# Attention shares normalised by a matmul with a diagonal of reciprocal sums, on 8 cores of a Trainium2 chip

## The chip, the cores and the metric

The kernel runs on the 8 cores of one Trainium2 chip. Every core computes one tile of 128 tokens of the output and shares nothing with the others but the memory that they read. The metric is the device time of the slowest core, in microseconds. A profile shows one execution, on the slowest core unless another is named; here that is core 1.

## What is computed

A network of two layers over 1024 tokens of width 1024. The first layer is a gated linear recurrence, the second a sliding-window attention with 16 query heads, 4 key heads, chunks of 64 tokens (own chunk and the one before) and a sink logit per head. Each layer ends in an MLP of width 4096 with a squared ReLU. The part that matters here:

```
p = softmax(concat([s, sink]))[..., :-1]       # s: scores of one query, 128 valid keys
o = einsum('bhgnqk,bnkhd->bnqhgd', p, v)       # then o @ w_o, gate, residual x
h = modulate(rmsnorm(x, norm_mlp), sh2, sc2)   # then the MLP of the second layer
```

## The kernel before

Work is written out by hand per engine, with counting semaphores between them; each engine runs its instructions in the order written. TensorE ("PE" in the profile) does matmuls and turns (a transpose, with the 128x128 identity as the moving operand). VectorE (DVE), ScalarE (ACT) and GpSimd (POOL) do the rest; SyncE (SP) issues the weight loads.

**Attention.** The 16 heads come in four groups of four, a = 0 to 3. For each group:

- TensorE: `att_scores(a)`, 8 small matmuls into two banks.
- VectorE: `maxima(a)` writes scaled and masked scores to `p_b`, 128 queries by 192 keys per head, and their maxima.
- ScalarE: `exps(a)`, four exponentials on `p_b` and one on the sinks.
- VectorE: `sums(a)`, three instructions; the last puts the reciprocal sums in `stat[:, 7, m]`.
- GpSimd (lines 520 to 525): multiplies the 128x768 values of `p_b` by the reciprocal sums, and counts `as_norm`.
- TensorE: `att_turn(a)` waits for `as_norm`, then turns each head's `p_b` in two pieces (keys 0 to 127 into bank 4, keys 128 to 191 into bank 5): 8 turns.
- ScalarE: `turned(a)` copies both banks to `pT0`, `pT1`.
- TensorE: `att_out(a)`, 8 matmuls of shares and values.
- ScalarE: `heads_hi(a)` rounds the result, VectorE: `heads_lo(a)` takes the rest.

The orders in which the engines come to this: TensorE runs `att_scores` 0 to 2, then turn 0, `att_scores(3)`, out 0, turn 1, out 1, turn 2, out 2, turn 3, out 3, then `wide("so")`, the output projection. ScalarE runs exps 0, exps 1, then for each a: exps a+2 stands behind `heads_hi(a)`, that is turned 0, `heads_hi(0)`, exps 2, turned 1, `heads_hi(1)`, exps 3, turned 2, and so on (`exps(a + 1)` is called at the head of step a). VectorE runs maxima 0, then maxima a+1, sums a and one split of weights for each a, and all four `heads_lo` come only behind sums 3. `att_out(2)` waits for `heads_lo(0)` because it writes the same bank.

**Row norm.** After `wide("so")`, VectorE's `stream1(0)` adds the gated result to `xt` (128 tokens by 1024) and sums its squares; ScalarE and GpSimd make the reciprocal root, `stat[:, 4, 0:1]`; VectorE writes `xn1 = xt * stat` (line 1285); TensorE turns the eight 128x128 pieces of `xn1` (line 1706); ScalarE makes `hf1` and `h1` from them; the first MLP matmul of the second layer (`tile_units`, part `m1`) follows piece by piece. The MLP and the final norm are the rest of the kernel.

A helper, `turn`, records all turns under line 1584; matmuls are all under line 1317. In the profile the names lose their numbers: `xn` is `xn1`, `pT` is `pT0` and `pT1`.

Of the kernel before, what the change touches and what calls it, by code (L numbers as in the profile page):

```python
# [17 lines left out]
P = 128  # L18
# [5 lines left out]
HALO = 64  # L24
# [15 lines left out]
KEYS = OWN  # L40
# [92 lines left out]
def build(nc, x_rows_in, xT, weights, ada, cbc_in, cols, consts_in, spans_in, masks_in, fin_in, out):  # L133
    f32, f32r, u8 = mybir.dt.float32, mybir.dt.float32r, mybir.dt.uint8
    ALU, ACT, AX = mybir.AluOpType, mybir.ActivationFunctionType, mybir.AxisListType
    ctx = ExitStack()
    with ctx:
        def sb(name, shape, dt=f32):
            return ctx.enter_context(nc.sbuf_tensor(name, shape, dt))

        def sem(name):
            return ctx.enter_context(nc.semaphore(name))
# [25 lines left out]
        stat = sb("stat", [P, 8, 16])  # L168
# [4 lines left out]
        def in_zone(name, kb, shape, dt=f32):  # L173
            return nc.alloc_sbuf_tensor_at(name, shape, dt, offset=int(z_at + kb * KB))

        def in_h(name, kb, shape, dt=f32):
            return nc.alloc_sbuf_tensor_at(name, shape, dt, offset=int(h_at + kb * KB))
# [52 lines left out]
        p_b = in_h("p_b", 0, [P, AT_HEADS, KEYS])  # L230
# [6 lines left out]
        rows = in_h("rows", 60, [P, D])  # L237
        diag = in_zone("diag", 38, [P, KT, P])
        xt = in_zone("xt", 26, [P, D])
        o_hl1 = in_zone("o_hl1", 0, [P, KT, 2, P], f32r)  # L240
        h1 = in_zone("h1", 0, [P, KT, 2, P], f32r)
        xn1 = in_zone("xn1", 14, [P, D])
# [9 lines left out]
        banks2 = [ctx.enter_context(nc.psum_tensor(f"bank{2 * i}_{2 * i + 1}", [P, 2 * BANK], f32))  # L252
                  for i in range(4)]
        bank = [banks2[i // 2][:, (i % 2) * BANK:(i % 2 + 1) * BANK] for i in range(8)]
# [24 lines left out]
        a_zero, sco_ready, sch_ready, mo_done, mh_done = (sem(n) for n in ("a_zero", "sco_ready", "sch_ready", "mo_done", "mh_done"))  # L279
# [9 lines left out]
        as_ready, as_step, sm_step, as_exp, as_norm = (sem(n) for n in ("as_ready", "as_step", "sm_step", "as_exp", "as_norm"))  # L289
        pt_ready, pt_done, pv_ready, oh_done, ol_done = (  # L290
            sem(n) for n in ("pt_ready", "pt_done", "pv_ready", "oh_done", "ol_done"))
        y_ready, y_step = sem("y_ready"), sem("y_step")
        f_step, fr_done, x1t_ready, h1f_done, h1hi_done, h1_ready = (
            sem(n) for n in ("f_step", "fr_done", "x1t_ready", "h1f_done", "h1hi_done", "h1_ready"))
# [7 lines left out]
        def col(name, i=0, n=1):  # L302
            return vecs[:, COLS[name] + i:COLS[name] + i + n]

        def const(name, a=0, n=P):
            return consts[:, CONSTS[name] + a:CONSTS[name] + a + n]
# [4 lines left out]
        ident, ones = col("ident", 0, P), const("ones")  # L311
# [29 lines left out]
        def wait(eng, s, v):  # L341

            if v > 0:
                eng.wait_ge(s, v)
# [21 lines left out]
        def gate_bank(g, n):  # L366
            return bank[(n + 4 * g) % 8]
# [108 lines left out]
        @block.gpsimd  # L476
        def _(eng):
            eng.memset(ones_m[:, :], 1.0).then_inc(ones_set, 1)
            eng.memset(minus_half[:, :], -0.5).then_inc(set_done, 1)
            eng.memset(eps[:, :], EPS).then_inc(set_done, 1)  # L480

            eng.wait_ge(set_done, 2)
            for j in range(TILES):
                eng.wait_ge(ms_done, j + 1)
                eng.tensor_tensor(stat[:, 2, j:j + 1], stat[:, 1, j:j + 1], minus_half[:, :], ALU.pow).then_inc(rstd_done, 1)

            def own_start():

                eng.wait_ge(kt_done, GROUPS * (TILES - 1))
                eng.wait_ge(s_step, GROUPS * (TILES - 1))  # L490
                eng.memset(a_own[:, :, :], 0.0)
                eng.memset(a_halo[:, :, :], 0.0).then_inc(a_zero, 1)

                eng.wait_ge(o_done, GROUPS)
                eng.wait_ge(o_ready, GROUPS)
                eng.dma_start(x[:, :, :], xT.rearrange("k p n -> p k n")).then_inc(more_in, 16)


            for t in range(ADA_FIRST, ADA_TILES):
                s = ada_slot(t)[0]  # L500
                if t < ADA_FIRST + EARLY_ADA:
                    eng.wait_ge(ada_done, 11)
                    if s >= ADA_SLOTS:
                        eng.wait_ge(lo_done, EARLY_RAW + s - ADA_SLOTS + 1)
                else:
                    before = max(v for v in range(ADA_FIRST, t) if slots[v - ADA_FIRST] == s)
                    eng.wait_ge(ada_done, before + 1)
                eng.dma_start(late_ada_place(t), ada[t]).then_inc(ada_in[s], 16)  # L508
                if t == ADA_FIRST + ADA_SLOTS - 1:
                    eng.wait_ge(table_in, 16 * MASKS_IN)  # L510
                    eng.tensor_copy(masks[:, :], stage[:, :]).then_inc(masks_set, 1)
                if t == ADA_BEFORE + ADA_SLOTS - 1:
                    own_start()

            wait(eng, pa_free, OWN_AT["kv"])
            eng.memset(pT1[HALO:P, :, :], 0.0)
            eng.memset(va[HALO:P, 1, :], 0.0).then_inc(a_zero, 1)
            eng.dma_start(fin[:, :], fin_in).then_inc(more_in, 16)

            eng.wait_ge(a_zero, 2)  # L520
            for a in range(4):
                m = slice(4 * a, 4 * a + 4)
                eng.wait_ge(sm_step, 3 * a + 3)
                eng.tensor_tensor(p_b[:, m, :], p_b[:, m, :], stat[:, 7, m].rearrange("p (s o) -> p s o", o=1)  # L524
                                  .broadcast_to([P, 4, KEYS]), ALU.mult).then_inc(as_norm, 1)

            for i in range(2):
                eng.wait_ge(fms_done, i + 1)
                eng.wait_ge(set_done, 2)
                eng.tensor_tensor(stat[:, 4 + i, 0:1], stat[:, 4 + i, 0:1], minus_half[:, :], ALU.pow).then_inc(fr_done, 1)  # L530
# [351 lines left out]
        def _(eng):  # L882
# [227 lines left out]
            for g in range(GROUPS):  # L1110
                m = slice(4 * g, 4 * g + 4)
                o = o_b[:, m, :].rearrange("p h n -> p (h n)")
# [127 lines left out]
            def sums(a):  # L1240
                m = slice(4 * a, 4 * a + 4)
                at = 3 * a
                eng.wait_ge(as_exp, a + 1)
                eng.tensor_reduce(stat[:, 5, m], p_b[:, m, :], AX.X, ALU.add).then_inc(sm_step, 1)
                eng.wait_ge(sm_step, at + 1)
                eng.tensor_tensor(stat[:, 6, m], stat[:, 5, m], stat[:, 4, m], ALU.add).then_inc(sm_step, 1)
                eng.wait_ge(sm_step, at + 2)
                eng.reciprocal(stat[:, 7, m], stat[:, 6, m]).then_inc(sm_step, 1)

            def heads_lo(a):  # L1250
                eng.wait_ge(oh_done, a + 1)
# [30 lines left out]
            lo_upto(PARTS["m1"] + 1)  # L1282
            eng.wait_ge(fr_done, 1)
            eng.wait_ge(f_step, 1)
            eng.tensor_scalar(xn1[:, :], xt[:, :], stat[:, 4, 0:1], None, ALU.mult).then_inc(f_step, 2)
            lo_upto(PARTS["m1"] + 3)
            for k in range(KT):
                eng.wait_ge(h1f_done, k + 1)
# [26 lines left out]
        def _(eng):  # L1315
            def mm(o, a, b, start, stop, loose=False):
                return eng.matmul(o, a, b, start=start, stop=stop, skip_group_check=loose)  # L1317


            for j in range(TILES):  # L1320
                eng.wait_ge(rdiag_done, j + 1)
                wait(eng, xn_done, j - 3)
                for k in range(KT):
                    ins = mm(banks2[j % 4][:, k * P:(k + 1) * P], x_rows[:, j, k * P:(k + 1) * P], row_diag(j), True, True)
# [17 lines left out]
            for g in range(GROUPS):  # L1342
# [15 lines left out]
                if g == 0:  # L1358

                    eng.wait_ge(xn_done, TILES)  # L1360
                    for k in range(KT):
                        u, at = k // 2, k % 2 * BANK
# [4 lines left out]
                        for n in range(GATES_TOGETHER):  # L1367
# [4 lines left out]
                            ins = mm(gate_bank(g, n), hi, wl, False, k == KT - 1, True)  # L1372
# [79 lines left out]
            for g in range(GROUPS):  # L1452
                for t, b in ((1, 0), (0, 2)):
                    for hh in range(4):
                        hc = slice((4 * g + hh) * P, (4 * g + hh + 1) * P)
                        ins = eng.transpose(bank[b + g][:, hh * P:(hh + 1) * P], k67[:, t, hc], ident)
# [126 lines left out]
            def turn(out, src, m=P):  # L1583
                return eng.transpose(out, src, ident)

            for k in range(KT):
                ins = turn(banks2[3][:, k * P:(k + 1) * P], x[:, k, HALO:OWN])
# [28 lines left out]
            for gq in range(2):  # L1616
# [4 lines left out]
                if gq == 0:  # L1621

                    eng.wait_ge(kv_done, 4)
                    for t in range(2):
                        turn(bank[4][:, t * P:(t + 1) * P], vTa[:, t, 0:P])
                        ins = turn(bank[5][0:HALO, t * P:(t + 1) * P], vTa[:, t, P:OWN])
                    ins.then_inc(vt_ready, 1)
                    gate_row(0)
            for gq in range(2):
                eng.wait_ge(q_out, gq + 1)  # L1630
                for c in range(4):
                    ins = turn(bank[2 + gq][:, c * P:(c + 1) * P], q_b[:, (4 * gq + c) * P:(4 * gq + c + 1) * P])
# [16 lines left out]
            def att_turn(a):  # L1649
                eng.wait_ge(as_norm, a + 1)  # L1650
                if a == 0:
                    eng.wait_ge(va_done, 1)
                wait(eng, pt_done, a)
                for s in range(4):
                    turn(bank[4][:, s * P:(s + 1) * P], p_b[:, 4 * a + s, 0:P])
                    ins = turn(bank[5][0:HALO, s * P:(s + 1) * P], p_b[:, 4 * a + s, P:KEYS])
                ins.then_inc(pt_ready, 1)

            def att_out(a):
# [43 lines left out]
            gate_row(1)  # L1703
            eng.wait_ge(f_step, 3)
            for k in range(KT):
                ins = turn(banks2[1][:, k * P:(k + 1) * P], xn1[:, k * P:(k + 1) * P])
            ins.then_inc(x1t_ready, 1)
            eng.wait_ge(row_done, 2)

# [128 lines left out]
```

## Time and profile before

| | |
|---|---|
| time, median of 3 runs | 753.3 us (752.11 to 753.96) |
| the profiled execution's own time | 752.35 us |
| its span on core 1, the slowest | 750.3 us |
| spans of the eight cores | 739.6 to 750.3 us |
| TensorE busy | 656.5 us, 87% of the span |
| VectorE busy | 560.2 us, 75% |
| ScalarE busy | 387.6 us, 52% |
| GpSimd busy | 74.7 us, 10% |

The span runs from the first to the last instruction of a core. What a change moves is read from the stage in which it stands: attention from about 590 to 619 us on core 1, the row norm from about 631 to 641 us.

### The profile page before, as it was taken

The numbers are of one execution on the slowest core, as the hardware profiler recorded it, in microseconds if no ns is written. First come the engines' busy times: TensorE is split into PE (matmuls) and PEld (weight loads), VectorE is DVE, ScalarE is ACT, GpSimd is POOL, SyncE is SP. The second block draws the span as 40 slices with busy tenths as digits, with TensorE's granted clock in tenths as the row PEclk, the third lists the DMA queues.
The fourth block names the chain that finished last, engine by engine and source line by source line (L and its number), as shares of the span: only waits on it lengthen the run. The fifth ranks groups of instructions, "written<-read, shape, count | busy, mean of one in ns | idle before, by whom it ended". The sixth has DMA issues, their size and how long they took to land.

```text
span 750.3 us, 9817 instructions; the slowest of 8 cores (739.6 to 750.3 us)
## 1 busy us (share of the span) xinstructions
PE 656.5 (87%) x3632; PEld 569.4 (76%) x3632; DVE 560.2 (75%) x918; ACT 387.6 (52%) x593; POOL 74.7 (10%) x124
## 2 busy tenths in 40 slices
PE   5599899995899959998898999999979467999993
PEld 5488577884667859887787999999968355788782
DVE  4795586746878666497686999898866857799793
ACT  3767531222531146842465666655556546887770
POOL 2101012212202210000000000011100230000000
PEclk9799999998899989999998999999989889799997
DMA  8994458878649898111444777899993535699850
GB/s 260 338 324 159 153 180 285 254 246 279 203 142 309 275 313 261 53 58 57 127 129 186 223 227 229 253 291 342 321 354 113 209 128 180 216 321 353 287 213 28
DMA packets 45599, 166.51 MB, mean 222 GB/s; under 512 B 5056, under 2 KB 5184, under 8 KB 45552
## 3 DMA queue, kind: packets, MB, share of 16 engines
q1 hardware_dynamic: 31392, 114.24, 46.2%
q0 software_dynamic: 14160, 51.65, 21.9%
q8 instruction: 29, 0.48, 0.3%
q14 instruction: 18, 0.15, 0.1%
HBM read 165.35 MB, written 0.52 MB: 221 GB/s over the span
## 4 chain that ended last, share of the span: by engine, by line
PE 29%; DMA 23%; DVE 22%; issue 20%; ACT 3%; SPq 1%; POOL 1%; DVEq 0%; ACTq 0%; POOLq 0%
PE bank L1317 29%; DMA ada_raw<-in_ada 14%; DVE ada_raw L897 5%; DVE w_lo L890 4%; DMA ada_h<-in_ada 3%; DMA raw_mlp<-in_weights 2%; DMA raw<-in_ada 2%; DVE e_b L1018 2%; DMA raw<-in_weights 2%; DVE h L419 1%; DVE raw L897 1%; ACT w_hi L545 1%; POOL p_b L524 1%; DVE ada_h L897 1%; SPq L443 1%
## 5 line engine op out<-in xcount | busy, mean ns | idle before, releaser
L1317 PE MATMUL bank<-w_hi,h 128*128 128x512 f32 x640 | 207.5, 406 | 11.8 <-DVE h L419 7.7
L890 DVE TENSOR_TENSOR w_lo<-raw,w_hi 128x1024 fp32r<-128x1024 f32 x108 | 130.2, 1221 | 39.0 <-ACT w_hi L545 37.6
L1317 PEld LDWEIGHTS bank<-w_hi,h 128*128 128x128 f32 x640 | 122.3, 194 | 40.8 <-issue 11.4
L545 ACT ACTIVATE w_hi<-raw 128x1024 fp32r<-128x1024 f32 x108 | 113.5, 1057 | 70.4 <-DMA raw<-in_weights 49.6
L1317 PE MATMUL bank<-w_lo,h 128*128 128x512 f32 x320 | 127.9, 400 | 0.0
L897 DVE CUSTOM_DVE_ANT_0 ada_raw<-ada_raw,cact 128x1024 f32<-128x1024 f32 x81 | 97.9, 1223 | 39.3 <-DMA ada_raw<-in_ada 39.0
L1317 PE MATMUL bank<-hl,w_hi 128*128 128x384 f32 x288 | 89.2, 379 | 7.3 <-DVE hl L1151 7.3
L508 POOL DMA_DIRECT2D ada_raw<-in_ada x78 | 42.0, 539 | 348.4 <-DVE ada_sum L897 348.4
L1317 PE MATMUL bank<-hl,w_lo 128*128 128x192 f32 x288 | 75.1, 261 | 0.0
L1317 PE MATMUL bank<-hid,w_hi 128*128 128x384 f32 x256 | 72.9, 359 | 0.0
L1317 PEld LDWEIGHTS bank<-w_lo,h 128*128 128x128 f32 x320 | 61.7, 193 | 13.9
L1317 PE MATMUL bank<-hid,w_lo 128*128 128x192 f32 x256 | 64.1, 250 | 0.0
L1317 PEld LDWEIGHTS bank<-hl,w_hi 128*128 128x128 f32 x288 | 56.7, 197 | 9.2 <-issue 7.8
L890 DVE TENSOR_TENSOR w_lo<-raw_mlp,w_hi 128x1024 fp32r<-128x1024 f32 x50 | 60.5, 1221 | 3.4 <-ACT w_hi L545 2.5
L545 ACT ACTIVATE w_hi<-raw_mlp 128x1024 fp32r<-128x1024 f32 x50 | 52.6, 1055 | 11.9 <-PE bank L1317 8.6
L1317 PEld LDWEIGHTS bank<-hl,w_lo 128*128 128x128 f32 x288 | 58.1, 202 | 0.0
L656 ACT ACTIVATE t_b<-bank 128x192 f32<-128x192 f32 x68 | 22.6, 332 | 52.2 <-PE bank L1317 52.0
L1317 PEld LDWEIGHTS bank<-hid,w_lo 128*128 128x128 f32 x256 | 48.9, 191 | 0.0
L1317 PEld LDWEIGHTS bank<-hid,w_hi 128*128 128x128 f32 x256 | 48.1, 188 | 0.0
L1317 PE MATMUL bank<-h,w_hi 128*128 128x384 f32 x128 | 39.4, 374 | 8.1 <-DVE qg L1006 8.1
L1317 PE MATMUL bank<-w_hi,hid 128*128 128x512 f32 x128 | 39.7, 391 | 1.5 <-DVE w_lo L890 1.5
L645 ACT ACTIVATE v_ring<-bank 128x512 f32<-128x512 f32 x12 | 7.2, 598 | 62.2 <-PE bank L1317 62.2
(216 smaller groups left out, 1092.7 us busy)
## 6 DMA issues: line engine op xcount, KB each, us to landing
raw<-in_weights SPq DMA_DIRECT2D x108, 512.0 KB, 6.0
ada_raw<-in_ada POOLq DMA_DIRECT2D x78, 512.0 KB, 6.3
raw_mlp<-in_weights SPq DMA_DIRECT2D x50, 512.0 KB, 6.4
raw<-in_ada POOLq DMA_DIRECT2D x18, 512.0 KB, 5.8
ada_raw<-in_weights SPq DMA_DIRECT2D x15, 512.0 KB, 7.4
raw_more<-in_weights SPq DMA_DIRECT2D x10, 512.0 KB, 7.4
x_rows<-in_x SPq DMA_DIRECT2D x8, 512.0 KB, 9.8
ada_h<-in_ada SPq DMA_DIRECT2D x8, 512.0 KB, 18.6
```

The source lines that it names most:

```text
L419: eng.tensor_tensor(h[:, k, 1, :], hf_all[:, k % 2, :], h[:, k, 0, :].bitcast(f32), ALU.subtract)\
L443: eng.dma_start(x_rows[:, j, :], x_rows_in[j]).then_inc(x_in[j], 16)
L508: eng.dma_start(late_ada_place(t), ada[t]).then_inc(ada_in[s], 16)
L524: eng.tensor_tensor(p_b[:, m, :], p_b[:, m, :], stat[:, 7, m].rearrange("p (s o) -> p s o", o=1) .broadcast_to([P, 4, KEYS]), ALU.mult).th ...
L545: eng.activation(w_hi[:, v % SPLIT, :], raw_place(v), ACT.Copy).then_inc(hi_done, 1)
L645: eng.activation(value_tile(n, gc), value_bank(g, n), ACT.Copy).then_inc(v_done, 1)
L656: eng.activation(t_b[:, i % 2, :], product_bank(i)[:, OWN:2 * OWN], ACT.Copy).then_inc(pa_t, 1)
L890: eng.tensor_tensor(w_lo[:, v % SPLIT, :], raw_place(v), w_hi[:, v % SPLIT, :].bitcast(f32), ALU.subtract).then_inc(lo_done, 1)
L897: eng.tensor_tensor_reduce(out=place, in0=place, in1=cact[:, 0, :], scale=1.0, scalar=0.0, op0=ALU.mult, op1=ALU.add, accum_out=ada_sum[:, ...
L1018: ins = eng.tensor_tensor(spans4[:, :, :, side, :], spans4[:, :, :, side, :], src[:, :, :, side, :], ALU.mult)
L1317: return eng.matmul(o, a, b, start=start, stop=stop, skip_group_check=loose)
```

## The change

GpSimd no longer multiplies `p_b`. VectorE instead builds, behind the reciprocals of each group, four diagonal matrices 128x128 with the reciprocal sums on the diagonal (`p_diag`, two sets of four, used in turns), and counts `as_norm`. TensorE turns and scales at once: a matmul with the raw `p_b` as the stationary operand and the diagonal as the moving one takes the place of each turn. In the row norm the 128x1024 product becomes one 128x128 diagonal, and the eight turns of `xn1` become eight matmuls of `xt` with it.

```
+        p_diag = in_zone("p_diag", 8, [P, 2, 4, P])
 (GpSimd)
-            eng.wait_ge(a_zero, 2)
-            for a in range(4):
-                m = slice(4 * a, 4 * a + 4)
-                eng.wait_ge(sm_step, 3 * a + 3)
-                eng.tensor_tensor(p_b[:, m, :], p_b[:, m, :], stat[:, 7, m].rearrange("p (s o) -> p s o", o=1)
-                                  .broadcast_to([P, 4, KEYS]), ALU.mult).then_inc(as_norm, 1)
 (VectorE, end of sums)
+                eng.wait_ge(sm_step, at + 3)
+                wait(eng, pt_ready, a - 1)
+                eng.tensor_tensor(p_diag[:, a % 2, :, :], ident.rearrange("p (o n) -> p o n", o=1).broadcast_to([P, 4, P]),
+                                  stat[:, 7, m].rearrange("p (s o) -> p s o", o=1).broadcast_to([P, 4, P]),
+                                  ALU.mult).then_inc(as_norm, 1)
 (VectorE, row norm)
-            eng.tensor_scalar(xn1[:, :], xt[:, :], stat[:, 4, 0:1], None, ALU.mult).then_inc(f_step, 2)
+            eng.tensor_scalar(p_diag[:, 0, 0, :], ident, stat[:, 4, 0:1], None, ALU.mult).then_inc(f_step, 2)
 (TensorE, att_turn)
-                    turn(bank[4][:, s * P:(s + 1) * P], p_b[:, 4 * a + s, 0:P])
-                    ins = turn(bank[5][0:HALO, s * P:(s + 1) * P], p_b[:, 4 * a + s, P:KEYS])
+                    share = p_diag[:, a % 2, s, :]
+                    mm(bank[4][:, s * P:(s + 1) * P], p_b[:, 4 * a + s, 0:P], share, True, True)
+                    ins = mm(bank[5][0:HALO, s * P:(s + 1) * P], p_b[:, 4 * a + s, P:KEYS], share, True, True)
 (TensorE, row norm)
-                ins = turn(banks2[1][:, k * P:(k + 1) * P], xn1[:, k * P:(k + 1) * P])
+                ins = mm(banks2[1][:, k * P:(k + 1) * P], xt[:, k * P:(k + 1) * P], p_diag[:, 0, 0, :], True, True)
```

## Rows read from the trace of the kernel before

**Rows 1.** The page, its first line.

```profile
span 750.3 us, 9817 instructions; the slowest of 8 cores (739.6 to 750.3 us)
```

**Rows 2.** Cores: span and mean granted clock.

```profile
core 1: 750.3 us, clock 0.942
...
core 5: 748.9 us, clock 0.945
```

**Rows 3.** Waits, 589 to 640 us: total, times, longest.

```profile
PE bank L1584 <- POOL p_b L524: 7.8, 2, 6.5
...
PE bank L1584 <- DVE xn L1285: 4.6, 1, 4.6
```

**Rows 4.** Timeline of GpSimd, core 1: start, duration, instruction, idle before it.

```profile
597.74 2.29 POOL L524 TENSOR_TENSOR p_b<-p_b,stat 128x768 f32<-128x768 f32 x1 [9.24 <-DVE stat L1248]
...
613.80 1.47 POOL L524 TENSOR_TENSOR p_b<-p_b,stat 128x768 f32<-128x768 f32 x1 [2.13 <-DVE stat L1248]
```

**Rows 5.** Timeline of VectorE, core 1.

```profile
597.41 0.18 DVE L1248 RECIPROCAL stat<-stat 128x4 f32<-128x4 f32 x1
...
612.36 0.95 DVE L1244 TENSOR_REDUCE stat<-p_b 128x4 f32<-128x768 f32 x1 [2.01 <-ACT stat L825]
...
613.64 0.72 DVE L1252 TENSOR_TENSOR o_hl<-bank,o_hl 128x256 fp32r<-128x256 f32 x2
```

**Rows 6.** Timeline of TensorE, core 1, attention and row norm.

```profile
600.08 1.97 PE L1584 MATMUL bank<-vecs,p_b 128*128 128x128 f32 x8 [6.54 <-POOL p_b L524]
...
603.56 2.39 PE L1317 MATMUL bank<-pT,va 128*64 128x128 f32 x16
605.88 1.10 PE L1584 MATMUL bank<-vecs,p_b 128*128 128x128 f32 x8
...
614.18 1.55 PE L1317 MATMUL bank<-pT,va 128*64 128x128 f32 x16 [1.35 <-DVE o_hl L1252]
615.66 1.09 PE L1584 MATMUL bank<-vecs,p_b 128*128 128x128 f32 x8
617.92 1.58 PE L1317 MATMUL bank<-pT,va 128*64 128x128 f32 x16 [1.16 <-ACT pT L830]
...
637.24 1.97 PE L1584 MATMUL bank<-vecs,xn 128*128 128x128 f32 x8 [4.59 <-DVE xn L1285]
640.59 1.19 PE L1317 MATMUL bank<-w_hi,h 128*128 128x512 f32 x2 [1.38 <-DVE h L1290]
```

**Rows 7.** Timeline of TensorE, core 1, matmuls of the first layer.

```profile
344.81 2.19 PE L1317 MATMUL bank<-qg,kT 128*128 128x128 f32 x16
...
352.25 6.81 PE L1317 MATMUL bank<-e_b 128*128 128x128 f32 x64
```

**Rows 8.** Tiles, core 1: count, min/median/max ns, first and last start.

```profile
L1211 DVE TENSOR_TENSOR diag<-vecs,modv x2: 1216/1216/1216, 573.7 to 623.5; 128x1024 f32<-128x1024 f32 x2
...
L1302 DVE TENSOR_TENSOR rq<-r x8: 684/684/687, 649.9 to 691.9; 128x512 f32<-128x512 f32 x8
...
L1237 DVE TENSOR_SCALAR stat<-stat x4: 170/170/172, 593.7 to 605.9; 128x4 f32<-128x4 f32 x4
...
L1285 DVE TENSOR_SCALAR xn<-xt,stat x1: 753/753/753, 636.4 to 636.4; 128x1024 f32<-128x1024 f32 x1
```

**Rows 9.** Timeline of ScalarE, core 1.

```profile
606.27 1.48 ACT L824 ACTIVATE p_b<-p_b,stat 128x192 f32<-128x192 f32 x4
...
607.75 0.58 ACT L829 ACTIVATE pT<-bank 128x512 f32<-128x512 f32 x1
```

**Rows 10.** Stretches of core 1: busy by engine, then clock (1.00 full), DMA share, GB/s.

```profile
602.00:606.00 4.00, 4.00 (x26) 3.39 (x26) 3.65 (x9) 1.08 (x3) 2.36 (x1) 0.59 0.73 273
640.00:650.00 10.00, 9.41 (x29) 7.47 (x30) 6.94 (x13) 8.96 (x20) 0.00 (x0) 0.69 0.46 152
```

**Rows 11.** Timeline of TensorE on core 5: turn 0, out 1, out 3.

```profile
596.95 1.97 PE L1584 MATMUL bank<-vecs,p_b 128*128 128x128 f32 x8 [6.54 <-POOL p_b L524]
...
605.81 2.88 PE L1317 MATMUL bank<-pT,va 128*64 128x128 f32 x16 [1.88 <-ACT pT L830]
...
617.77 1.58 PE L1317 MATMUL bank<-pT,va 128*64 128x128 f32 x16 [1.16 <-ACT pT L830]
```

## The prediction

> **What bounds the kernel now.** I read the first line and the engines' shares first: TensorE is busy most of the span, so a change pays only where TensorE stands still or where its own work shrinks [rows 1]. Then the waits of the stretch that the diff touches. TensorE stands before the turns of attention for GpSimd's product, 7.8 us in 2 waits, 6.5 of them before turn 0, and 4.6 us before the row norm's turns for VectorE's product [rows 3]. These are not what the change can win: GpSimd's product is only the last link of a chain that goes score, maximum, exponential, sum, product, turn, copy, output, and the next group's exponentials stand behind this group's `heads_hi` on ScalarE. So I followed that chain through the timelines of GpSimd, VectorE and TensorE [rows 4 to 6]. Last, the stretches behind: from 640.59 us TensorE runs the MLP with hardly a gap (9.41 of 10 us busy) [rows 6, 10]. What the two stages lose or win therefore goes on to the end one for one.
>
> **What a turn and a matmul of full-precision values cost.** Eight turns leave 8 records, and the eight matmuls of `att_out` leave 16 [rows 6]: such a matmul is two records. At full clock 8 turns took 1.10 us [rows 6], and 16 records of 128x128 matmuls took 2.19 us in one place; 64 of them took 6.81, or 1.83 for 16 if I take 0.104 from start to start and 0.27 for the last [rows 7]. The 16 of `att_out`, with 64 stationary columns, took 1.58 [rows 6]. The new group is half of the one kind and half of the other: 2.07 us at 0.12 a record, bounds 1.58 and 2.19. At half clock (1.2 GHz instead of 2.4) 8 turns took 1.97 us [rows 6], 0.214 from start to start and 0.47 for the last; 16 records at that pace take 15 x 0.214 + 0.47 = 3.68 us.
>
> The Trainium skill speaks against the change here (Perfetto Trace Analysis, section "Transposes"): logical transposes should be the transpose operation and not a standard matmul, since the transpose skips the arithmetic. The trace agrees, as the two counts of records show. By the rule alone every turned group gets dearer and nothing is said of what leaves the chain.
>
> **Attention, group by group.**
>
> 1. Turn 0. The reciprocal ends at 597.59 [rows 5]. Before, the product began at 597.74 and took 2.29 us, and the turns began at 600.08 [rows 4, 6]. Now VectorE builds 128x512 values. The trace has no such instruction; a two-input one of that size takes 0.684, a diagonal of twice the size 1.216 [rows 8]. I take 0.69 (below 0.68 nothing of that size lies; upper bound 1.2). The turns begin at 597.63 + 0.69 + 0.05 = 598.37, 1.71 us earlier, run at half clock and take 3.68 instead of 1.97: they end at the same moment, near 602.05. All that leaves the chain here comes back on TensorE.
> 2. Output 0 took 2.39 us where 1.58 is its time at full clock [rows 6], because the clock was at half for most of 602 to 606 (mean 0.59, so about 3.3 of 4 us) [rows 10]. It came up after 5 us of unbroken work since 600.08. Now that work begins 1.7 us earlier, so output 0 may meet the full clock: -0.75 us. I take it, with 0 as the other bound.
> 3. Turn 1 was not waiting for GpSimd: it began right behind output 0 at 605.88. It costs 2.07 instead of 1.10, +0.97. But its copy waited at ScalarE anyway until exps 2 had ended, 607.75 [rows 9], 0.77 behind the turn's end. With exps 2 earlier by 0.75, turn 1 ends at 605.13 + 2.07 = 607.20, and the copy begins at 607.24: 0.5 us earlier than before. Output 1, exps 3 and sums 3 follow at -0.5.
> 4. VectorE is late next. Its `heads_lo(0)` stood behind sums 3 at 613.64 [rows 5], and `att_out(2)` waited 1.35 us for it until 614.18 [rows 6]. Behind sums 3 there now stands diagonal 3, +0.65 (0.69, 0.04 of wait for the reciprocal, less the overlap of two instructions). So `heads_lo(0)` and output 2 stand at -0.5 + 0.65 = +0.15. Turn 2 has ended by then (GpSimd's 2.36 us are gone, and 1 us is added): it is hidden. The diagonals 0 to 2 lie in VectorE's queue before maxima 2 and 3 and sums 2; there VectorE waits for ScalarE at sums 2 and 3, 2.01 us before sums 3 [rows 5], which is their cover; without it each would cost 0.65.
> 5. Turn 3 stands right behind output 2 (615.66) and its copy and output 3 behind it, with nothing to hide it: +1.0. GpSimd's last product (613.80 to 615.27) [rows 4] had been hidden behind output 2, so its end wins nothing.
>
> Attention ends at +0.15 + 1.0 = +1.15 us.
>
> **Row norm.** The 128x1024 product took 0.753, one over 4 columns 0.170 [rows 8]; 128 columns lie at about 0.25: -0.5. The clock was at half for the eight turns, 1.97 us [rows 6], after 4.6 us in which TensorE stood still; it stands still 4.1 us now, so I leave it at half: 3.68, +1.71 (if it is still full, 2.07: +0.1). Sum +1.2. Nothing else waits there: GpSimd's and ScalarE's small steps are the same, and GpSimd's queue is only emptier.
>
> **What the clock gives back.** Behind the row norm the MLP began at half clock: 0.69 as the mean of 640 to 650 is 6.2 us at half, 3.1 us of work lost [rows 10]. It came up 5.7 us after 640.59. Before that there had been 2 us of work and a gap of 1.4. Now there are 3.7 us of work and the same gap, so the clock can come up earlier, in some executions at once. That is worth between 0 and 2.85 us (half of the 5.7). I take 1.2, since no row has such a stretch.
>
> **Sum:** 1.15 + 1.2 - 1.2 = +1.15 us on core 1. The profiled execution took 752.35 us, so 753.5; the median of the runs shown is 753.3, 0.95 above it, and the forecast there 754.4 us. A measurement of this kernel can tell about 0.3%, or 2.3 us, from no change: the forecast is "no change".
>
> **Rivals.**
>
> - *The matmuls cost what they cost and the clock gives nothing back.* Then the sum is 1.15 + 0.5 (output 0 stays at half clock, and its copy chain with it) + 1.2 = +2.9, up to +3.6 with the upper bounds of the diagonal and the pace: 756.2 to 756.9. For it: the turns of the row norm at half clock did nothing for the MLP's start [rows 6, 10]. Against: 5 us of work brought the clock up at 605 us.
> - *Doubled work on TensorE holds the clock up, and the kernel is faster.* On core 5, output 1 ran at half clock (2.88 us against 1.58), and from turn 0 to output 3 it took 617.77 - 596.95 = 20.8 us; core 1 took 617.92 - 600.08 = 17.8 [rows 6, 11]. Core 5's span is 1.4 us behind core 1's [rows 2]. With turns twice as long, TensorE works more of each round, and such drops can vanish: -3.0. With all 2.85 of the MLP's start the sum on such a core is 1.15 - 3.0 + 1.2 - 2.85 = -3.5, or 749.8. It decides once the slowest core is one with drops and gets both. Against: core 1, the slowest, has no drop to lose. The Trainium skill (TensorE: Matmul & The Clock Gate, "PE-mode transpose") says that a transpose does not count as busy work for the clock; matmuls in place of turns would then bring the clock up sooner, for this rival. No row shown here tells turns from matmuls in that.
> - *The change does not shorten anything, because VectorE, not GpSimd, sets the end of attention.* That is step 4: were the diagonal 1.2 us, output 2 stands at +0.65 and the sum is +1.65, still within the bound. It is a size of the first case and no case of its own.
>
> **How the numbers follow.** First case (a part of the clock comes back, +0.2 to +2.2): 0.5. Clock gives nothing or the costs are at their upper ends, above +2.3: 0.24. Clock gives all, but on cores without drops, -2.2 to +0.2: 0.14. Clock gives all on the slowest core, below -2.3: 0.12. So faster 0.12, same 0.64, slower 0.24. The range leaves out half of the outer cases and takes in the medians' own spread of about 1 us: 751.0 to 757.2.
>
> **What the changed profile would show.** Right: 16 records per group at line 1317 with `p_b`, 3.7 us for group 0 and near 2.1 for the others; a diagonal of 0.69 behind each reciprocal, turn 0 starting some 1.7 us sooner behind the reciprocal and ending where it did; output 2 waiting for `heads_lo(0)`; from turn 0's old place to output 3's end +1.2; the row norm's instruction near 0.25 and 16 records in 3.7 us; the MLP's half-clock stretch shorter than 5.7 us. Wrong: matmul groups below 1.6 us, a diagonal above 0.9, the row norm's matmuls at full clock, the half-clock stretch as long as before, or a slowest core with other drops of the clock in attention than core 1 had.

## The result, and the profile after

The changed kernel is slower: median 762.05 us of 10 runs against 753.2 of the kernel before, ratio 1.0122 (95% interval 1.0099 to 1.0145), about +9 us. Measured twice more beside other kernels it gave 1.0094 (1.0003 to 1.0184) and 1.0092 (1.0062 to 1.0122), about +7. The forecast was 754.4 with a range of 751.0 to 757.2; the measured time lies above it. The page, to be set beside [rows 1]:

```profile
span 760.8 us, 9898 instructions; the slowest of 8 cores (741.6 to 760.8 us)
...
PE 673.0 (88%) x3672; PEld 579.9 (76%) x3672; DVE 561.7 (74%) x922; ACT 387.4 (51%) x593; POOL 66.2 (9%) x120
```

TensorE has 16.5 us more of busy time, for 40 more records: 32 for the groups of attention, 8 for the row norm. The timeline of TensorE on the slowest core, to be set beside [rows 6]:

```profile
600.34 5.45 PE L1316 MATMUL bank<-p_diag,p_b 128*128 128x128 f32 x16 [4.09 <-DVE p_diag L1245]
605.72 1.65 PE L1316 MATMUL bank<-kTa,qT 64*128 64x192 f32 x8
607.30 2.88 PE L1316 MATMUL bank<-pT,va 128*64 128x128 f32 x16
610.11 3.57 PE L1316 MATMUL bank<-p_diag,p_b 128*128 128x128 f32 x16
...
616.35 3.19 PE L1316 MATMUL bank<-p_diag,p_b 128*128 128x128 f32 x16
620.92 2.54 PE L1316 MATMUL bank<-pT,va 128*64 128x128 f32 x16 [1.37 <-DVE o_hl L1251]
623.39 3.75 PE L1316 MATMUL bank<-p_diag,p_b 128*128 128x128 f32 x16
628.30 1.58 PE L1316 MATMUL bank<-pT,va 128*64 128x128 f32 x16 [1.16 <-ACT pT L824]
...
647.16 3.79 PE L1316 MATMUL bank<-p_diag,xt 128*128 128x128 f32 x16 [4.12 <-DVE p_diag L1284]
652.33 1.19 PE L1316 MATMUL bank<-w_hi,h 128*128 128x512 f32 x2 [1.39 <-DVE h L1289]
```

The groups with `p_b`, one per group of heads, took 5.45, 3.57, 3.19 and 3.75 us, not 3.68 and 2.07. The row norm's 16 records, all with 128 stationary columns, took 3.79, near the 3.68 that had been worked out. The stretches of the same core give the clock of the first and the third group (columns as in [rows 10]):

```profile
600.30:605.70 5.40, 5.36 (x16) 3.16 (x16) 5.19 (x11) 0.00 (x0) 0.00 (x0) 0.50 1.02 416
...
616.30:619.60 3.30, 3.25 (x18) 1.95 (x16) 1.18 (x3) 1.87 (x7) 0.00 (x0) 1.00 0.44 158
```

So 5.45 us is the group at half clock and 3.19 at full clock; 3.57 and 3.75 met both. The groups' weight loads (PEld) show where the time goes, here at half clock:

```profile
600.34 0.50 PEld L1316 LDWEIGHTS bank<-p_diag,p_b 128*128 128x128 f32 x2 [4.60 <-DVE p_diag L1245]
601.06 0.29 PEld L1316 LDWEIGHTS bank<-p_diag,p_b 128*64 128x64 f32 x2 [0.23 <-issue]
601.68 0.50 PEld L1316 LDWEIGHTS bank<-p_diag,p_b 128*128 128x128 f32 x2 [0.33 <-issue]
602.40 0.29 PEld L1316 LDWEIGHTS bank<-p_diag,p_b 128*64 128x64 f32 x2 [0.23 <-issue]
```

The loading stands still for 0.23 us at every step from 128 to 64 stationary columns and for 0.33 us at every step back; the profile shows nothing that it waits for. One head takes 1.34 us from start to start, where four records at 0.214 would take 0.86.

VectorE and its diagonals, same core:

```profile
599.38 0.18 DVE L1242 RECIPROCAL stat<-stat 128x4 f32<-128x4 f32 x1
599.59 0.69 DVE L1245 TENSOR_TENSOR p_diag<-vecs,stat 128x512 f32<-128x512 f32 x1
...
620.36 0.75 DVE L1251 TENSOR_TENSOR o_hl<-bank,o_hl 128x256 fp32r<-128x256 f32 x2
...
646.82 0.29 DVE L1284 TENSOR_SCALAR p_diag<-vecs,stat 128x128 f32<-128x128 f32 x1 [0.52 <-POOL stat L524]
```

A measure that needs no slowest core is what is called the stage below: the time from the first start of maxima 0 on VectorE to the first turn of the MLP on TensorE, on each core of the profiled execution, worked out from the cores' timelines. All that the kernels of this study change lies inside it, but for `all_wide`'s handling of the values, a little earlier; from there to the end a core took 95.8 to 95.9 us, whatever the kernel, but for two cores each in the profiles of `no_norm` and `vector_product`, which ran at a lower clock behind this stage and in part inside it (107.3 us to the end) and are left out.

| kernel | stage, mean of cores, us | against before | attention alone, smallest |
|---|---|---|---|
| before | 63.8 (62.5 to 65.0) | | 28.0 |
| after (three profiles) | 69.9, 69.8, 69.6 | +6.1, +5.9, +5.8 | 33.6 |
| `att_only` | 68.8 | +5.0 | 33.5 |
| `row_only` | 64.4 | +0.5 | 27.7 |
| `grouped` | 65.2 | +1.4 | 29.4 |
| `all_wide` | 64.7 | +0.8 | 29.3 |
| `no_norm` | 60.8 (six cores) | -3.1 | 25.6 |
| `vector_product` | 61.8 (six cores) | -2.1 | 26.3 |
| `vector_product_again` | 64.5 | +0.7 | 29.3 |
| `warm_before` | 61.0 | -2.8 | 26.3 |
| `warm_more` | 58.3 (58.2 to 59.1) | -5.5 | 26.3 |
| `best_of_both` | 58.5 (58.2 to 59.5) | -5.3 | 26.3 |

"Attention alone" runs from the same start to the end of output 3, and the smallest value is that of the core on which the clock cost least.

### The profile page after: what moved, and what is told of

Same layout as the page of the kernel before. It is cut to its first block, busy times and chain, and to the rows that moved or that the text cites. A ratio compares the mean times of both kernels' runs of the same rounds, so it can differ in the third digit from the quotient of the medians.

```text
span 760.8 us, 9898 instructions; the slowest of 8 cores (741.6 to 760.8 us)
## 1 busy us (share of the span) xinstructions
PE 673.0 (88%) x3672; PEld 579.9 (76%) x3672; DVE 561.7 (74%) x922; ACT 387.4 (51%) x593; POOL 66.2 (9%) x120
## 4 chain that ended last, share of the span: by engine, by line
PE 31%; issue 24%; DMA 20%; DVE 18%; ACT 3%; SPq 2%; POOL 1%; DVEq 0%; ACTq 0%; POOLq 0%
PE bank L1316 31%; DMA ada_raw<-in_ada 9%; DVE ada_raw L891 4%; DMA raw<-in_ada 3%; DVE w_lo L884 3%; DMA raw<-in_weights 3%; DMA ada_h<-in_ada 3%; DMA raw_mlp<-in_weights 2%; DVE e_b L1012 2%; DVE raw L891 1%; SPq L427 1%; ACT w_hi L539 1%; DVE h L420 1%; SPq L444 1%; DVE xn L1149 1%
## 5 line engine op out<-in xcount | busy, mean ns | idle before, releaser
L891 DVE CUSTOM_DVE_ANT_0 ada_raw<-ada_raw,cact 128x1024 f32<-128x1024 f32 x81 | 97.9, 1223 | 34.4 <-DMA ada_raw<-in_ada 33.6
L1316 PEld LDWEIGHTS bank<-w_lo,h 128*128 128x128 f32 x320 | 61.8, 193 | 13.9
L1316 PEld LDWEIGHTS bank<-hl,w_lo 128*128 128x128 f32 x288 | 58.2, 202 | 0.0
L639 ACT ACTIVATE v_ring<-bank 128x512 f32<-128x512 f32 x12 | 7.2, 596 | 62.5 <-PE bank L1316 62.5
```

Of the source, the lines that this page charges most:

```text
L639: eng.activation(value_tile(n, gc), value_bank(g, n), ACT.Copy).then_inc(v_done, 1)
L891: eng.tensor_tensor_reduce(out=place, in0=place, in1=cact[:, 0, :], scale=1.0, scalar=0.0, op0=ALU.mult, op1=ALU.add, accum_out=ada_sum[:, ...
```

## The experiments

Theory A: a full-precision matmul right behind one of another stationary width (128 columns against 64) holds up TensorE's weight load, and this carries the loss. Rivals: the groups are dear in any order, or by the change of bank; the row norm and the clock carry the loss; VectorE does.

**Attention alone, row norm alone.** `att_only` is the changed kernel with these two lines of the kernel before; `row_only` is the kernel before with their counterparts.

```
-  eng.tensor_scalar(p_diag[:, 0, 0, :], ident, stat[:, 4, 0:1], ...)      # VectorE
+  eng.tensor_scalar(xn1[:, :], xt[:, :], stat[:, 4, 0:1], ...)
-  ins = mm(banks2[1][...], xt[...], p_diag[:, 0, 0, :], True, True)       # TensorE
+  ins = turn(banks2[1][...], xn1[...])
```

> Only the attention part of the change (diagonals and matmuls with p_b); the row norm is that of the kernel before. Theory A (the loss sits in the attention groups, 3.19 us at full clock and 5.45 at half where 2.07 and 3.68 were forecast): +4 to +8 us against before, most of the change's +9. Rival (the loss is mostly the row norm's matmuls and the clock behind them): +1 to +3 us. The groups' records should read 3.19 and 5.45 us again.

> Only the row norm's part of the change; attention is that of the kernel before. Theory A: 0 to +2 us (16 records in 3.7 us at half clock instead of 8 in 1.97, VectorE 0.47 us shorter, and a little back from an earlier full clock). Rival (the row norm carries half of the loss or more): +4 us or more.

`att_only`: 1.0061 (1.0037 to 1.0086), about +4.6 us; stage +5.0. `row_only`: 0.9993 (0.9972 to 1.0015); stage +0.5. One line of TensorE's timeline of each, `att_only` first, core 5 in both:

```profile
605.60 3.19 PE L1316 MATMUL bank<-p_diag,p_b 128*128 128x128 f32 x16
```

```profile
640.81 3.79 PE L1318 MATMUL bank<-p_diag,xt 128*128 128x128 f32 x16 [4.13 <-DVE p_diag L1286]
```

The loss sits in attention. Of `row_only`'s +0.5, the row norm up to the MLP's first matmul is +1.3 and the MLP's start -0.4 in the mean of the cores; the other -0.4 lies in attention, which is not changed there. So the row norm's part is what the prediction made of it (+1.2), but for a smaller gift of the clock.

**The same matmuls in another order.**

```
 for s in range(4):
     mm(bank[4][:, s * P:(s + 1) * P], p_b[:, 4 * a + s, 0:P], p_diag[:, a % 2, s, :], True, True)
-    ins = mm(bank[5][0:HALO, s * P:(s + 1) * P], p_b[:, 4 * a + s, P:KEYS], ...)
+for s in range(4):
+    ins = mm(bank[5][0:HALO, s * P:(s + 1) * P], p_b[:, 4 * a + s, P:KEYS], ...)
```

> The changed kernel, but each group runs its four matmuls with 128 stationary columns first and the four with 64 columns behind them; the same work. Theory A (a full-precision matmul of one stationary width right behind one of the other width stalls the weight load): 16 records take about 2.0 to 2.3 us at full clock and 3.7 at half, and the whole is 3 to 6 us below the changed kernel, so +3 to +6 against before. Rival B (the groups are dear by themselves, by their operands or two banks): 3.2 and 5.4 us again, and the whole at the changed kernel's +9.

0.9999 (0.9978 to 1.0020). TensorE on core 5:

```profile
590.36 3.98 PE L1316 MATMUL bank<-p_diag,p_b 128*128 128x128 f32 x16 [4.76 <-DVE p_diag L1245]
595.50 1.58 PE L1316 MATMUL bank<-pT,va 128*64 128x128 f32 x16
597.01 2.17 PE L1316 MATMUL bank<-p_diag,p_b 128*128 128x128 f32 x16
...
606.42 1.55 PE L1316 MATMUL bank<-pT,va 128*64 128x128 f32 x16 [2.39 <-DVE o_hl L1251]
607.90 2.18 PE L1316 MATMUL bank<-p_diag,p_b 128*128 128x128 f32 x16
```

And the weight loads on core 3, where the one step of width in group 0 is the one halt of 0.22 us inside the group:

```profile
601.59 1.78 PEld L1316 LDWEIGHTS bank<-p_diag,p_b 128*128 128x128 f32 x8 [4.59 <-DVE p_diag L1245]
603.60 1.57 PEld L1316 LDWEIGHTS bank<-p_diag,p_b 128*64 128x64 f32 x8 [0.22 <-issue]
608.94 1.93 PEld L1316 LDWEIGHTS bank<-p_diag,p_b 128*128 128x128 f32 x16 [0.17 <-issue]
```

Eight matmuls with the same operands and the same results take 2.17 instead of 3.19 us at full clock and 3.98 instead of 5.45 at half, and the loss in time is gone. The groups' times are those of theory A, but for 3.98 where it said 3.7; the groups are not dear by themselves. The time fell by more than was expected: +3 to +6 us against before had been written down, and the interval is -1.7 to +1.5. The stage's +1.4 lies within it.

**One width, banks still in turns.** The second piece takes keys 64 to 191, so all stationary operands have 128 columns; what follows reads rows 64 to 127 of bank 5, and the zeroed halves and the values' halo move to fit.

```
-  ins = mm(bank[5][0:HALO, s * P:(s + 1) * P], p_b[:, 4 * a + s, P:KEYS], share, True, True)
+  ins = mm(bank[5][:, s * P:(s + 1) * P], p_b[:, 4 * a + s, HALO:KEYS], share, True, True)
```

> The changed kernel, but the second piece of each head takes keys 64 to 191 as 128 stationary columns, into all rows of bank 5; the copies, the zeroed halves and the values' halo move to rows 64 to 127. The order still alternates between banks 4 and 5. Theory A (the change of width stalls): 16 records take 2.2 to 2.7 us at full clock and 3.8 at half, as the row norm's groups do. Rival C (the change of bank stalls, not of width): 3.2 and 5.4 us again.

1.0009 (0.9986 to 1.0032). TensorE on core 0:

```profile
599.64 3.78 PE L1316 MATMUL bank<-p_diag,p_b 128*128 128x128 f32 x16 [4.09 <-DVE p_diag L1245]
604.87 1.58 PE L1316 MATMUL bank<-pT,va 128*64 128x128 f32 x16
606.38 2.05 PE L1316 MATMUL bank<-p_diag,p_b 128*128 128x128 f32 x16
```

More columns are loaded than before and it is quicker, 2.05 and 3.78 us (2.2 to 2.7 and 3.8 had been expected). Banks 4 and 5 still alternate, so the bank is not the cause; the alternation of the width is. Why the load halts at a change of width, no run shows.

**The changed kernel again.** Twice, with no edit.

> The changed kernel itself, unchanged, beside the others of this call. It is +1.2% in the first measurement; attention alone was +0.6% in another. Theory A (the stalled groups carry all of it) wants the whole to come out near attention alone, +0.5 to +1.0% (+4 to +8 us); if it stays at +1.2% or more, the row norm adds something together with attention that it does not add alone.

> The changed kernel once more, beside the others. The stage from maxima 0 to the MLP's first turn took 68.7 to 71.7 us in its two profiles and 62.5 to 65.1 before, 6 us more. Theory A wants +5 to +8 us against before; +10 us or more would mean that something outside this stage pays too.

1.0094 and 1.0092, intervals above, against 1.0061 for `att_only`. Stage +5.9 and +5.8. The interval of the first of the two, 1.0003 to 1.0184, is too wide to test anything. Theory A's +5 to +8 holds in the third measurement.

**No normalisation at all.** GpSimd's loop is taken out of the kernel before, and the turns wait for the reciprocals; this kernel leaves out the division by the sums.

```
-  eng.wait_ge(as_norm, a + 1)
+  eng.wait_ge(sm_step, 3 * a + 3)
```

> The kernel before without any normalisation of the shares: GpSimd's product is left out and the turns wait for the reciprocals, so attention is computed unnormalised. This is the most that any way of taking GpSimd's product out of the chain can win. My theory, that the product is only a link of a chain and partly hidden (turn 1 and turn 3 do not wait for it): -1 to -3 us. Rival (all four products, 8.5 us, are on the path): -6 us or more.

1.0013 (0.9932 to 1.0094): the time tells nothing, the interval is too wide. The stage does: -3.1 us. With the order of all else as it is, that is about the most that a normalisation placed elsewhere can win here, of 8.5 us that GpSimd's four products last.

**VectorE makes the product.** The turns stay turns. `vector_product` also puts `heads_lo(0)` before sums 3; `vector_product_again` (in spite of its name) is the same without that.

```
 eng.reciprocal(stat[:, 7, m], stat[:, 6, m]).then_inc(sm_step, 1)
+eng.wait_ge(sm_step, at + 3)
+eng.tensor_tensor(p_b[:, m, :], p_b[:, m, :], stat[:, 7, m]..., ALU.mult).then_inc(as_norm, 1)
...
+if a == 3:
+    heads_lo(0)
 sums(a)
```

> The kernel before, but the 128x768 product of each group is made by VectorE right behind its reciprocal (about 0.95 us instead of GpSimd's 1.5 to 2.4), the turns stay turns, and heads_lo(0) stands before sums 3 instead of behind it. Theory: -0.5 to -2 us, since turn 0 starts about 1.3 us earlier at no cost on TensorE. Rival (VectorE becomes late for attention's end): 0 to +2 us.

> The kernel before with GpSimd's product made by VectorE, but heads_lo(0) left behind sums 3. If VectorE is what is late next at output 2, this loses what vector_product had won in the stage from maxima 0 to the MLP's first turn: 1 to 2.5 us more there than vector_product, -1 to +1 us against before.

0.9948 (0.9856 to 1.0039), undecided by time, stage -2.1; and 1.0040 (1.0009 to 1.0070), stage +0.7. TensorE, first `vector_product` on core 3, then the one without the move on core 6:

```profile
599.10 1.09 PE L1583 MATMUL bank<-vecs,p_b 128*128 128x128 f32 x8 [1.19 <-DVE p_b L1244]
601.36 1.58 PE L1316 MATMUL bank<-pT,va 128*64 128x128 f32 x16 [1.16 <-ACT pT L824]
```

```profile
616.14 1.09 PE L1581 MATMUL bank<-vecs,p_b 128*128 128x128 f32 x8 [1.95 <-DVE p_b L1244]
619.96 2.85 PE L1314 MATMUL bank<-pT,va 128*64 128x128 f32 x16 [2.73 <-DVE o_hl L1249]
```

Output 2 waits 2.73 us for `heads_lo(0)` behind sums 3, and on this core runs at half clock. With `heads_lo(0)` ahead of sums 3, TensorE waits only for ScalarE's copy. So the prediction's "VectorE is late next" is shown: `heads_lo(0)` moved ahead is worth 2.8 us of stage (1 to 2.5 had been expected). The time of the version without the move was 3 us over before, more than its stage's 0.7, which lies at the lower end of the interval, and than the expectation; that part is not explained.

**Filling TensorE's gaps.** Theory C: the clock falls while TensorE waits, and the work at half clock behind the wait costs time. The test is the kernel before with full-precision matmuls of constants into a bank that nobody reads at the time; they are called unread below.

```
 (before turn 0: 5; before the row norm's turns: 4, in warm_more 5)
+  mm(bank[4], const("ones"), consts[:, 0:BANK], True, True)
 (warm_more: one before each of outputs 1 to 3, into bank 0, and one before the MLP)
```

> The kernel before with matmuls that nobody reads in two idle stretches of TensorE: 5 of 128x512 full-precision values before turn 0 (idle there 6.5 us) and 4 before the row norm's turns (idle 4.6 us). They change no result. Theory C (the clock falls in these gaps, and the half clock behind them costs time): turn 0 at 1.1 instead of 1.97 us, scores 3 and output 0 at 0.9 and 1.6, the row norm's turns at 1.1, the MLP from its first matmul at full clock; -3 to -6 us. Rival (the added work delays the turns, or the clock falls elsewhere): -1 to +2 us.

> The kernel before with more of the unread matmuls than warm_before had: 5 before turn 0, one before each of outputs 1 to 3, 5 before the row norm's turns, one before the MLP. In warm_before the MLP still began at half clock on most cores. Theory C: from maxima 0 to the MLP's first turn 57.5 to 60 us instead of 62.5 to 65.1, and -4 to -5 us against before. Rival (the clock falls all the same, or an unread matmul delays an output): -2 us or less.

`warm_before`: 0.9997 (0.9911 to 1.0082), undecided, stage -2.8; on six of its eight cores the MLP's start still ran in part at half clock (12.9 us to its first turn, 11.6 on the other two). `warm_more`: 0.9943 (0.9921 to 0.9966), -4.3 us, stage -5.5. TensorE of `warm_more`, core 1:

```profile
600.69 4.56 PE L1317 MATMUL bank<-consts 128*128 128x512 f32 x10
607.29 1.09 PE L1584 MATMUL bank<-vecs,p_b 128*128 128x128 f32 x8 [2.04 <-POOL p_b L524]
608.31 0.92 PE L1317 MATMUL bank<-kTa,qT 64*128 64x192 f32 x8
609.54 1.58 PE L1317 MATMUL bank<-pT,va 128*64 128x128 f32 x16 [0.31 <-ACT pT L830]
...
642.70 1.09 PE L1584 MATMUL bank<-vecs,xn 128*128 128x128 f32 x8 [0.30 <-DVE xn L1285]
643.63 1.02 PE L1317 MATMUL bank<-consts 128*128 128x512 f32 x2
645.26 0.71 PE L1317 MATMUL bank<-w_hi,h 128*128 128x512 f32 x2 [0.61 <-DVE h L1290]
```

Turn 0 takes 1.09 instead of 1.97 us, output 0 1.58 instead of 2.39, the row norm's turns 1.09 instead of 1.97, and the MLP starts at full clock: its first two matmul records take 0.71 us, not 1.19 [rows 6]. On seven of eight cores the stage is within 0.1 us of 58.15. Against before, attention gives 3.3 us of the stage's 5.5 in the mean of the cores, the row norm's turns 0.8 and the MLP's start 1.4. Theory C is shown, at the low end of its price.

**Both.** `vector_product` with 4, 1, 1, 1, 5 and 1 such matmuls.

> VectorE makes the product and heads_lo(0) comes before sums 3, as in vector_product, and TensorE fills its gaps with matmuls that nobody reads: 4 before turn 0, one before each of outputs 1 to 3, 5 before the row norm's turns, one before the MLP. From the stages of the two parts (vector_product 61.0 to 62.4 us from maxima 0 to the MLP's first turn, warm_before 60.4 to 62.3, before 62.5 to 65.1): if the clock's share and the chain's share add up, about 57 to 59 us there, and -5 to -6 us against before. Rival (they overlap, since an earlier turn 0 leaves less half-clock work to save): -3 us.

0.9943 (0.9909 to 0.9977), stage -5.3: no better than `warm_more` alone. The two gains overlap, as the rival said, though its price of -3 us was too low: the time is -4.3 (-6.9 to -1.7) and the stage lies within the 57 to 59 us forecast for gains that add up. Attention's smallest is 26.3 us in `vector_product`, in `warm_more` and in both together; what holds it there was not tested. On core 1 the four unread matmuls before turn 0 met the half clock and lasted until turn 0, which began 0.06 us later than on the other cores, counted from maxima 0:

```profile
597.94 5.40 PE L1316 MATMUL bank<-consts 128*128 128x512 f32 x8
603.17 1.04 PE L1583 MATMUL bank<-vecs,p_b 128*128 128x128 f32 x8
```

`warm_more` and `best_of_both` are both quicker than the kernel before and the changed one.

## Why the prediction was wrong

**The step that failed is the price of a group of turned shares.** It said "2.07 us at 0.12 a record, bounds 1.58 and 2.19" and 3.68 at half clock. Measured: 3.19 and 5.45. Each row behind it was right [rows 6, 7], but each was a stretch of one stationary width, and the new group alternates between two; "half of the one kind and half of the other" was taken for a mean of prices. The eight turns alternate just as much and take 1.10 us [rows 6], which hid the question: what a turn does free of charge, the matmul does not. With one step of width the same work costs 2.17, with none 2.05, both inside the forecast's bounds. The Trainium skill (TensorEngine Tiling (Array Packing), "Key Properties") says that changing the tiling mode drains TensorE, and under "Available Configurations" it lists 128x64 beside 128x128. The halts of 0.23 and 0.33 us in the weight load fit that; that going from 128 to 64 stationary columns is such a change of mode is a reading of the page that no run shows, and the turns, which alternate without a halt, would have to be exempt from it. Read so, that rule spoke against this change and was not weighed; the one that was, on transposes, bears on the doubled records.

**The sum closes with the measured price.** Core 1, for which the forecast was worked out, had a fall of the clock in attention that it did not have before, so the cores without one come first. On cores where the clock does not fall within attention and is back before output 0 ends, it took 28.0 us before and 33.6 after, +5.6. The forecast of +1.15, plus 1.77 for group 0 at half clock (5.45 - 3.68), plus 1.12 each for groups 1 and 3 (3.19 - 2.07), plus 0.42 for output 0, which took 2.00 us and not 1.58 on such cores, is 5.58. Group 2 stayed hidden. On core 1 itself attention took 28.0 and 36.5 us, +8.4: the 5.6, and 2.8 more for the clock, which rose later (output 0's 2.88, group 1's 3.57) and fell once more (output 2's 2.54, group 3's 3.75). With +1.36 from the row norm and -1.20 from the MLP's start its stage grew by 8.6 us. Two stretches of core 1 show where the MLP's half clock ended, at 646.28 before (5.7 us after its first matmul) and at 655.38 after (3.1 us):

```profile
646.00:647.00 1.00, 1.00 (x6) 0.76 (x5) 1.00 (x2) 0.86 (x1) 0.00 (x0) 0.86 0.00 0
```

```profile
655.30:656.30 1.00, 1.00 (x5) 0.80 (x5) 0.51 (x2) 1.00 (x4) 0.00 (x0) 0.96 0.00 0
```

**Point by point.**

- *The diagonal takes 0.69 us.* Right: 0.691 to 0.694, 0.03 us behind the reciprocal. Counted from maxima 0, group 0 began 1.70 us sooner on core 1 (6.92 us, 8.62 before), where 1.71 was forecast. The wait before it fell by more, from 6.54 to 4.09 us, because the scores ahead of it ran at half clock in this execution.
- *Turn 0 ends where it did.* Wrong by the price of the group (5.45, not 3.68). In `grouped` it takes 3.98 us, 0.3 more than forecast.
- *Output 0 meets the full clock.* Wrong in the changed kernel on core 1 (2.88 us). In `grouped`, 1.58 on core 5, so it held where the group had its forecast price.
- *Turn 1 half hidden, turn 2 hidden, turn 3 in full.* Right in kind: group 2 ended at 619.54 and output 2 began at 620.92, after 1.37 us of waiting for `heads_lo(0)`.
- *VectorE is late next.* Right, and shown by moving `heads_lo(0)`.
- *Row norm +1.2.* About right. VectorE's instruction took 0.286, not 0.25, and TensorE's 16 records 3.79 us on four cores and 2.68 to 3.46 on the others, where the clock rose within them. From the first of them to the MLP's first matmul: 3.35 us before, 4.8 on average after. With 0.47 less of waiting ahead of it: +0.95; on core 1 alone, +1.36.
- *The clock gives back 1.2 us.* Right on core 1, for which it was worked out: from the MLP's first matmul to its first turn it took 13.9 us before and 12.7 after, and the stretch at half clock fell from 5.7 to 3.1 us. But core 1 was one of two cores that had that much to give. The mean of the eight cores fell from 13.0 to 12.7, and the estimate was "between 0 and 2.85": that it hit is luck.
- *Attention +1.15.* The mechanism was right with the stall gone: `grouped` +1.4 for undisturbed attention (29.4 against 28.0), and a stage of +1.4 in all, with no change in time that its interval can tell. The changed kernel's forecast fits a kernel that differs from it in the order of eight matmuls.
- *The rival "doubled work holds the clock up".* It may hold in part and was outweighed. Behind output 0, the clock fell within attention on six of eight cores before and on six of eight in `row_only`, which has the same attention; in the changed kernel it did on five, two and three of eight in its three profiles, and on two in `att_only`. These are few profiles. Even where no fall came, the changed attention took 33.6 us, more than the longest before, 31.1 with a fall.
- *The signs of being wrong.* One came true as it was put: the slowest core had another fall of the clock in attention than core 1 had before. Groups above the forecast's upper bound were not on the list.
- *The rival that ended at +2.9 to +3.6* had the sign and not the mechanism.

**What stays open.** The stage explains about +6 us. The second and the third measurement hold that in their intervals, the first (+7.5 to +10.9) doesn't. In the profiled pair the slowest core's span grew by 10.5 us: 8.6 are its stage, and it entered the stage 2.0 us later than its counterpart (593.4 against 591.5), before any changed instruction; entry times of the cores lie 10 to 22 us apart in the profiles, so this can be chance, but it was not tested. Nor does a run tell whether turns count toward TensorE's clock otherwise than matmuls do.

## What to carry to other kernels

Price a new group of matmuls in its own order: rows of one stationary width say nothing of a group that alternates between two, and sorting by width or padding to one width took the loss away here. A scaling folded into a transpose doubles TensorE's records there (16 for 8), so it can be expected to pay only where the scaling was the last link of a wait and TensorE has time to spare. Turn 0 was such a place, and even sorted by width its group gave back more (3.98 for 1.97 us) than the 1.7 us that left the chain. Where TensorE waits some microseconds and then works at half clock, filling the wait may be worth more than shortening it: 4.3 us here, against nothing measurable for the best form of this change.

## What the runs showed of the hardware that was not expected

Stationary widths of 128 and 64 in turns cost a group of 16 full-precision records 3.19 us instead of 2.17 (sorted) or 2.05 (all 128 wide) at full clock, and 5.45 instead of 3.98 or 3.78 at half. Transposes in the same turns showed no such cost: 8 records in 1.09 or 1.10 us, where eight of one width took 1.04 in the trace of the kernel before and 1.09 in that of `warm_more` (its row norm). And TensorE's unread matmuls in the gaps, 14 of them or some 13 us of extra work, made the kernel 0.57% faster.
